# A hybrid attention layer on eight cores: ScalarE's chains of dependent activations are each parted by one activation of other work

## The chip, the cores and the metric

The kernel runs as one program on all 8 cores of one Trainium2 chip, the same program on each with its own share of the data. The metric is the device time in microseconds (us) of the slowest core. Engines are named as in the profile: PE (TensorE), ACT (ScalarE), DVE (VectorE), POOL (GpSimd) and SP (SyncE). Each engine works through its own instructions in the order in which they are written, and waits on semaphores where another engine, or an earlier instruction, has to be done first.

## What is computed

One layer of a decoder for a prompt (4 sequences of 8192 positions, width 1024) and for one new position of each of 128 samples. Cut to what matters here:

```
h = rms_norm(x, norm_gain)
parts = split(h @ w_in)                    # all q, k, v, z and g of every head, one projection
q, k = rms_norm(q), rms_norm(k)            # of each head: x * rsqrt(mean(x*x) + eps) * gain
# mixer A: 3 groups (window, dilation) = (128,1), (512,4), (2048,16), 8 heads
# mixer B: window 128, 8 query heads on 2 kv heads, with a sink in the denominator
p = exp(q k / 8 - slope * distance), o = p v / sum(p)      # in a band of 128 steps
a = merge of the 3 groups by their denominators * silu(z_a)
b = o_b * silu(z_b)
y = x + (sigmoid(g_a) * (a @ w_branch_a) + sigmoid(g_b) * (b @ w_branch_b)) @ w_out
```

## The kernel before

Each core takes 4096 positions of the prompt in two blocks (superblocks) of 2048, each of four windows of 512 positions, and 16 of the samples. Everything is kept transposed: a tile has 128 channels (two heads) as partitions and 512 positions along it.

The work is a list M of units. A unit `norm` is one projection of a q or a k (8 matmuls of 128x512 into one of three PSUM banks), its square (ACT, L1322), the sum of squares over a head (one matmul with a matrix of ones, L1117), then `rsqrt` as two activations, Ln (L1346) and Exp (L1348), on a tile `nl`, and a multiply on DVE that scales the bank by `nl` and frees it (L1495; for half of the q's POOL then reorders the result, L1752). A unit `silu` projects z and computes 1/(1+exp(-z)) by three activations, each of which reads what the last one wrote: Exp (L1336), Ln (L1338), Exp (L1340); DVE multiplies (L1526). A unit `v` is 32 matmuls of 128x128 and a copy on DVE. Between the units stand the attention tiles: `score` (PE L1144, Exp on ACT L1363, mask multiply on DVE L1535), `pv` some tiles later (PE L1164), and `fin` where a head's two halves are done. A `fin` of mixer A adds the groups on DVE (`tt`, L1542), and for the second head ACT takes Ln of the two denominators (L1375, L1376) and Exp of both (L1378), after which POOL multiplies (L1759 and on) and SP stores. A `fin` of mixer B is Ln on ACT (L1386), a copy on DVE (`tt`, L1548), and with the second head one Exp (L1389).

A function `make_order` writes all this out as one list of steps by hand-set rates, and every engine's program goes through the same list and issues its part of each step. It puts the `norm` step of unit u behind matmul 5 of unit u+1:

```
for n in range(u.npe):
    order.append(("mm", u, n))
    if n == 5:
        order += [("norm", v, 0) for v in later]
        later = []
...
order.append(("post", u, 0))
if u.kind == "norm":
    later.append(u)
```

In the step `norm` PE issues L1117, ACT issues Ln and Exp one behind the other, and DVE the multiply. In `post` of a norm unit ACT issues the square, in `post` of a silu unit all three activations. PE waits for the square in L1117 of the next `norm` step, and for the bank of three projections ago at the first matmul of a projection (`s_pj`).

The stages in time: x is normalised, transposed and projected for the part before the core's own positions (to about 200 us), then mixer A of the prompt (to about 1380 us, its first block with the transposes of x), then mixer B (to about 1740 us; in it the pieces of the samples' own rows, whose stores are `sa<-ra`), then the gates, the merge, the output and the samples' attention (to the end). Copies of the caches (`sa<-ca`) are DMAs that are issued on ACT's queue all along.

## Time and profile before

| | us |
|---|---|
| three runs | 2273.93, 2282.02 (median), 2332.05 |
| the profiled execution, its own time | 2275.69 |
| its span, from first to last instruction, slowest core (5) | 2274.1 |
| span of the other cores | 2248.9 to 2271.8 |
| PE busy | 1896.1 (83%) |
| DVE busy | 1248.9 (55%) |
| ACT busy | 1221.5 (54%) |
| POOL busy | 424.6 (19%) |

Times of the sum stand against the profiled execution; 1.6 us lie around its span. Of an engine's busy share one has to ask in which stage it arose: ACT is at 0.6 to 0.9 until 1740 us and at 0.2 or less behind it. The granted clock is a share of full speed, and only the two levels 1.0 (2.4 GHz) and 0.5 (1.2 GHz) occur in this trace, so a mean of 0.92 is a time share of 16% at 1.2 GHz.

### The profile page before, as it was taken

To read this page: it belongs to the slowest core of one execution; us is meant where nothing else is said; L and a number is where in the kernel's file an instruction comes from. 1 tells how busy PE (TensorE), PEld (TensorE's weight loads), DVE (VectorE), ACT (ScalarE), POOL (GpSimd) and SP (SyncE) were. 2 spreads that over 40 slices of the span, in tenths; PEclk is the share of its full clock that TensorE was granted. 3 is DMA by queue.
4 is the path that set the end of the run, shared out by engine and by line. 5 is a ranking of instruction groups with operands and counts; after the bars stand their busy time and mean duration, and the time that the engine had idled before them with its cause. 6 is when DMAs were issued, how large, how long until landed. Compare 5 with 4: busy or idle time off the path is not lost.

```text
span 2274.1 us, 44235 instructions; the slowest of 8 cores (2248.9 to 2274.1 us)
## 1 busy us (share of the span) xinstructions
PE 1896.1 (83%) x14352; PEld 1075.4 (47%) x14352; DVE 1248.9 (55%) x1948; ACT 1221.5 (54%) x2190; POOL 424.6 (19%) x513
## 2 busy tenths in 40 slices
PE   3677776988889888899788887775877999999996
PEld 1454544555546555565355554342433445444442
DVE  3544455455455454545445545674674667766763
ACT  3544565676666666667466666784887211111110
POOL 0132101212122121121211211331222111111111
PEclk8798888999999889999799988998997999999998
DMA  7498644589646794479954696899464588777665
GB/s 174 136 224 219 158 139 135 159 185 194 178 149 163 163 206 142 149 165 188 179 142 156 157 185 136 156 172 173 119 164 117 174 207 232 196 211 200 179 192 146
DMA packets 133134, 387.66 MB, mean 170 GB/s; under 512 B 15392, under 2 KB 87600, under 8 KB 128656
## 3 DMA queue, kind: packets, MB, share of 16 engines
q10 hardware_dynamic: 5680, 178.06, 32.3%
q1 hardware_dynamic: 97024, 119.95, 19.0%
q0 software_dynamic: 30208, 86.82, 18.3%
q8 instruction: 124, 2.03, 0.4%
q14 instruction: 98, 0.80, 0.2%
HBM read 360.08 MB, written 230.06 MB: 260 GB/s over the span
## 4 chain that ended last, share of the span: by engine, by line
PE 55%; ACT 17%; issue 11%; DVE 7%; DMA 7%; ACTq 2%; another core or an unknown queue 0%; POOL 0%; DVEq 0%; SPq 0%; POOLq 0%
PE ps L1106 16%; PE ps L1103 9%; PE ps L1217 8%; PE ps L1164 5%; PE ps L1144 5%; PE ps L1236 4%; ACT nl L1346 3%; PE ps L1249 3%; PE ps L1117 3%; DMA sa<-ra 3%; ACT expt L1363 2%; ACT sq L1322 2%; DVE pt L1535 2%; ACT nl L1338 2%; ACT nl L1336 1%
## 5 line engine op out<-in xcount | busy, mean ns | idle before, releaser
L1106 PE MATMUL ps<-xT,rw 128*128 128x512 bf16 x2368 | 632.2, 402 | 20.5 <-DMA xT<-scr_x 9.8
L1535 DVE TENSOR_TENSOR pt<-expt,mask 128x512 bf16<-128x512 f32 x512 | 386.3, 771 | 245.8 <-ACT expt L1363 229.7
L1106 PEld LDWEIGHTS ps<-xT,rw 128*128 128x128 bf16 x2368 | 236.9, 105 | 257.2 <-issue 69.6
L1363 ACT ACTIVATE expt<-ps 128x512 f32<-128x512 f32 x512 | 295.3, 596 | 78.9 <-PE ps L1144 69.6
L1346 ACT ACTIVATE nl<-ps,epsS 128x512 f32<-128x512 f32 x257 | 175.2, 682 | 165.1 <-PE ps L1117 163.8
L1322 ACT ACTIVATE sq<-ps 128x512 bf16<-128x512 f32 x257 | 149.3, 581 | 194.1 <-PE ps L1106 193.5
L1103 PE MATMUL ps<-rw,xT 128*128 128x128 bf16 x3328 | 238.8, 234 | 10.2 <-issue 10.0
L1103 PEld LDWEIGHTS ps<-rw,xT 128*128 128x128 bf16 x3328 | 227.1, 124 | 19.3 <-issue 13.7
L1117 PE MATMUL ps<-sq,bonesB 128*128 128x512 bf16 x257 | 102.5, 399 | 150.3 <-ACT sq L1322 131.1
L1164 PE MATMUL ps<-pt,rd 128*128 128x128 bf16 (+1 forms) x1280 | 189.2, 279 | 30.4 <-DVE tt L1548 20.9
L1752 POOL COPY ra<-sq 128x512 bf16<-128x512 bf16 x64 | 57.9, 905 | 655.1 <-DVE sq L1495 654.0
L1144 PE MATMUL ps<-ra,rd 64*128 64x128 bf16 (+1 forms) x1280 | 158.8, 239 | 22.4 <-ACT expt L1363 15.6
L1348 ACT ACTIVATE nl<-nl 128x512 f32<-128x512 f32 x257 | 160.5, 624 | 24.5 <-ACT nl L1346 1.2
L1759 POOL TENSOR_TENSOR ld<-ld,ra 128x512 f32<-128x512 f32 x64 | 73.8, 1153 | 486.3 <-ACT ld L1378 252.0
L1217 PE MATMUL ps<-xT,rc 128*128 128x512 bf16 x640 | 155.3, 391 | 7.0 <-ACT nl L1427 4.1
L1436 ACT ACTIVATE rw<-rw 128x8 f32<-128x8 f32 x64 | 13.3, 208 | 259.7 <-DVE rw L1636 259.7
L1164 PEld LDWEIGHTS ps<-pt,rd 128*128 128x128 bf16 x1280 | 102.0, 109 | 91.7 <-issue 75.9
L1144 PEld LDWEIGHTS ps<-ra,rd 64*128 64x128 bf16 x1280 | 78.1, 104 | 137.6 <-issue 127.1
L1249 PE MATMUL ps<-ra,rd 128*128 128x512 bf16 x512 | 122.7, 385 | 6.9 <-DVE ld L1601 6.1
L1236 PE MATMUL ps<-rw,rb 128*128 128x512 bf16 x512 | 121.9, 381 | 6.5 <-DVE rd L1596 6.5
L1117 PEld LDWEIGHTS ps<-sq,bonesB 128*128 128x128 bf16 x257 | 25.7, 100 | 205.9 <-issue 193.9
L1495 DVE SCALAR_TENSOR_TENSOR rd<-ps,qkgS,nl 128x512 bf16<-128x512 f32 (+2 forms) x90 | 65.1, 724 | 97.0 <-ACT nl L1348 92.9
(173 smaller groups left out, 2521.1 us busy)
## 6 DMA issues: line engine op xcount, KB each, us to landing
xT<-scr_x SPq DMA_DIRECT2D x40, 1024.0 KB, 9.3
sa<-ca ACTq DMA_DIRECT2D x32, 1020.0 KB, 8.9
ra<-ca POOLq DMA_DIRECT2D x48, 512.0 KB, 7.3
rw<-win POOLq DMA_DIRECT2D x72, 256.0 KB, 12.0
rb<-x SPq DMA_DIRECT2D x32, 512.0 KB, 5.6
rb<-xh SPq DMA_DIRECT2D x16, 512.0 KB, 8.3
scr_x<-xT POOLq DMA_DIRECT2D x8, 1024.0 KB, 8.5
scr_ab<-ra SPq DMA_DIRECT2D x64, 128.0 KB, 5.5
```

The lines of the kernel that those rows point to most:

```text
L1103: ins = pe.matmul(bank[:, 128 * i:128 * i + 128], lhsT=x_of(u)[:, k, off:off + step * 127 + 1:step], rhs=wt[:, k, :], start=(k == 0), stop ...
L1106: ins = pe.matmul(bank[:, 0:u.ncols], lhsT=wt[:, n, :], rhs=rhs, start=(n == 0), stop=(n == 7))
L1117: pe.matmul(PS[3 + u.st][:, 0:u.ncols], lhsT=bonesB[:, :], rhs=SQ[u.si][:, 0:u.ncols], start=True, stop=True).then_inc(s_nsum, 1)
L1144: ins = pe.matmul(PS[3 + u.st][:, c0:c0 + w], lhsT=kap[rows, :], rhs=qap[rows, :], start=True, stop=True)
L1164: ins = pe.matmul(o(ub), lhsT=vap[:, 0:128] if u.h == 0 else vap[:, 64:192], rhs=PT[u.t % 4][:, c0:c0 + w], start=u.first and i == 0, stop ...
L1217: ins = pe.matmul(PS[u.bank][:, :], lhsT=WG[u.j][:, n, :], rhs=xT[:, n, 512 * u.w:512 * u.w + 512], start=(n == 0), stop=(n == 7))
L1236: ins = pe.matmul(PS[4 + half][:, :], lhsT=(WPA, WPB)[half][:, k, 128 * u.j:128 * u.j + 128], rhs=AB[u.gw % 2][:, 4 * half + k, :], start= ...
L1249: ins = pe.matmul(PS[UA if u.half == 0 else UB][:, :], lhsT=MIX[u.gw % 2][:, n, 128 * u.b:128 * u.b + 128], rhs=WOUT[:, n, 512 * u.half:51 ...
L1322: act.activation(out=SQ[u.si][:, 0:u.ncols], in_=PS[u.bank][:, 0:u.ncols], func=AF.Square).then_inc(s_sq, 1)
L1346: act.activation(out=nl[:, 0:u.ncols], in_=PS[3 + u.st][:, 0:u.ncols], func=AF.Ln, bias=epsS[:, 0:1], scale=1.0).then_inc(s_ln, 1)
L1363: act.activation(out=EXPT[u.t % 3][:, :], in_=PS[3 + u.st][:, :], func=AF.Exp, scale=0.125).then_inc(s_exp, 1)
L1535: dve.tensor_tensor(out=PT[u.t % 4][:, :].rearrange("p (a c) -> p a c", c=256), in0=EXPT[u.t % 3][:, :].rearrange("p (a c) -> p a c", c=25 ...
```

## The change

A new function `spread` goes once through the finished list of steps and takes the last links out of the chains. Exp of a norm becomes a step of its own, `rsq`; the second and third activation of a silu become `silu2` and `silu3`; Exp of the denominators becomes `finx`. A step that is taken out waits in a list `due` and is put back behind the next step in which ACT has an activation (`has_act`), at the latest before matmul 5 of the next unit, and before any step that is not a norm's or a silu's. What DVE and POOL did in `norm`, in `post` of a silu and in the `fin` of a second head (POOL's part) moves with it. PE's and SP's instructions keep their order, and none is added or taken away on any engine.

```
+    def has_act(what, u):
+        if what == "post":
+            return u.kind in ("norm", "silu") or (u.kind == "v" and u.vout is not None)
+        return what in ("score", "kout") or (what == "fin" and (u.kind != "A" or u.h == 1))
+
+    def spread(steps):
+
+        out, due = [], []
+
+        def advance():
+            what, u = due.pop(0)
+            out.append((what, u, 0))
+            if what == "silu2":
+                due.append(("silu3", u))
+
+        for step in steps:
+            what, u, n = step
+            if (what == "mm" and n == 5) or (what == "post" and u.kind not in ("norm", "silu")) or what in ("kout", "piece", "send"):
+                while due:
+                    advance()
+            out.append(step)
+            if has_act(what, u) and due:
+                advance()
+            if what == "norm":
+                due.append(("rsq", u))
+            elif what == "post" and u.kind == "silu":
+                due.append(("silu2", u))
+            elif what == "fin" and u.kind in ("A", "B") and u.h == 1:
+                due.append(("finx", u))
+        while due:
+            advance()
+        return out
+
+    order = spread(make_order())
...
                 act.activation(out=nl[:, :], in_=PS[u.bank][:, :], func=AF.Exp, scale=-1.0).then_inc(s_z1, 1)
+            elif what == "silu2":
+                nl = NL[u.ni]
                 q.wait_ge(s_z1, u.z + 1)
                 act.activation(out=nl[:, :], in_=nl[:, :], func=AF.Ln, bias=oneS[:, 0:1], scale=1.0).then_inc(s_z2, 1)
+            elif what == "silu3":
+                nl = NL[u.ni]
                 q.wait_ge(s_z2, u.z + 1)
                 act.activation(out=nl[:, :], in_=nl[:, :], func=AF.Exp, scale=-1.0).then_inc(s_zr, 1)
...
                 act.activation(out=nl[:, 0:u.ncols], in_=PS[3 + u.st][:, 0:u.ncols], func=AF.Ln, bias=epsS[:, 0:1], scale=1.0).then_inc(s_ln, 1)
+            elif what == "rsq":
+                nl = NL[u.ni]
                 q.wait_ge(s_ln, u.n + 1)
                 act.activation(out=nl[:, 0:u.ncols], in_=nl[:, 0:u.ncols], func=AF.Exp, scale=-0.5).then_inc(s_rn, 1)
...
                 act.activation(out=ld[H1, :], in_=t1[H0, :], func=AF.Ln).then_inc(s_ldl, 1)
-                q.wait_ge(s_ldl, u.ln + 2)
+            elif what == "finx":
+                ld = LD[u.li]
+                q.wait_ge(s_ldl, u.ln + (2 if u.kind == "A" else 1))
                 act.activation(out=ld[:, :], in_=ld[:, :], func=AF.Exp, scale=-1.0).then_inc(s_ldx, 1)
...
-            elif what == "norm":
+            elif what == "rsq":
                 q.wait_ge(d_early, 48)
...
-            elif what == "post" and u.kind == "silu":
+            elif what == "silu3":
                 q.wait_ge(s_zr, u.z + 1)
```

How this moves ACT's instructions shows at two places. The first is in mixer A, at the end of a window (the place at 944 to 952 us of the trace). In the names, `nl` is the tile of a norm's or a silu's chain, `expt` a tile's scores, `ld` the denominators, `tt` the sums of the groups, and `sa<-ca` a cache copy that is only issued there. ACT before:

```order
L1346 ACTIVATE nl<-ps,epsS 128x512
L1348 ACTIVATE nl<-nl 128x512
L1336 ACTIVATE nl<-ps 128x512
L1338 ACTIVATE nl<-nl,oneS 128x512
L1340 ACTIVATE nl<-nl 128x512
L1391 DMA sa<-ca 16x16320
L1363 ACTIVATE expt<-ps 128x512
L1375 ACTIVATE ld<-tt 64x512
L1376 ACTIVATE ld<-tt 64x512
L1378 ACTIVATE ld<-ld 128x512
L1322 ACTIVATE sq<-ps 128x512
```

ACT of the change at the same place (its lines 1385 and 1389 are Ln and Exp of a norm, 1371, 1375 and 1379 the three of the silu, 1404 the scores, 1416, 1417 and 1421 the denominators, 1357 the square):

```order
L1385 ACTIVATE nl<-ps,epsS 128x512
L1371 ACTIVATE nl<-ps 128x512
L1389 ACTIVATE nl<-nl 128x512
L1431 DMA sa<-ca 16x16320
L1404 ACTIVATE expt<-ps 128x512
L1375 ACTIVATE nl<-nl,oneS 128x512
L1416 ACTIVATE ld<-tt 64x512
L1417 ACTIVATE ld<-tt 64x512
L1379 ACTIVATE nl<-nl 128x512
L1421 ACTIVATE ld<-ld 128x512
L1357 ACTIVATE sq<-ps 128x512
```

The scores' Exp stood behind the whole silu and now stands ahead of its second activation; the silu's last one moved behind the two Ln of the denominators. The square is still the last of the eleven. On DVE the same place read, before:

```order
L1495 SCALAR_TENSOR_TENSOR sq<-ps,qkgS,nl 128x512
L1526 TENSOR_TENSOR ra<-ps,nl 128x512
L1535 TENSOR_TENSOR pt<-expt,mask 128x512
L1542 TENSOR_TENSOR tt<-ps,ra 128x512
L1535 TENSOR_TENSOR pt<-expt,mask 128x512
```

and now (1535 scales the q, 1575 is the mask, 1582 the sum `tt`, 1566 the silu's multiply):

```order
L1535 SCALAR_TENSOR_TENSOR sq<-ps,qkgS,nl 128x512
L1575 TENSOR_TENSOR pt<-expt,mask 128x512
L1582 TENSOR_TENSOR tt<-ps,ra 128x512
L1566 TENSOR_TENSOR ra<-ps,nl 128x512
L1575 TENSOR_TENSOR pt<-expt,mask 128x512
```

The silu's multiply moved from ahead of the mask and of `tt` to behind them. The second place is ACT where two norm units follow each other without a tile (before about 200 to 230 us, at the start of the first block), before:

```order
L1346 ACTIVATE nl<-ps,epsS 128x512
L1348 ACTIVATE nl<-nl 128x512
L1322 ACTIVATE sq<-ps 128x512
L1391 DMA sa<-ca 16x16384
L1346 ACTIVATE nl<-ps,epsS 128x512
L1348 ACTIVATE nl<-nl 128x512
```

and in the change:

```order
L1385 ACTIVATE nl<-ps,epsS 128x512
L1357 ACTIVATE sq<-ps 128x512
L1389 ACTIVATE nl<-nl 128x512
L1431 DMA sa<-ca 16x16384
L1385 ACTIVATE nl<-ps,epsS 128x512
L1357 ACTIVATE sq<-ps 128x512
```

The square of the next unit, for which PE waits, moved ahead of the Exp of the last one. Counted over the whole program, Ln of a norm is followed by a square in 116 cases, by a silu's first activation in 64 and still by its own Exp in 77; the silu's second activation is parted from the first in all 64 cases and from the third in 43; Exp of the denominators is parted from their Ln in 27 of 64.

## Rows read from the trace of the kernel before

**Rows 1.** Cores: span and mean granted clock of the slowest one.

```profile
core 5: 2274.1 us, clock 0.919
```

**Rows 2.** Busy time by stage: length, PE, PEld, DVE, ACT, POOL, clock, DMA share, GB/s.

```profile
400.00:1380.00 980.00, 859.54 (x7111) 529.42 (x7109) 488.21 (x717) 645.07 (x1099) 186.03 (x187) 0.92 0.72 168
1380.00:1780.00 400.00, 304.68 (x1958) 147.98 (x1959) 246.53 (x391) 291.35 (x494) 106.64 (x99) 0.89 0.72 153
1780.00:2274.00 494.00, 465.40 (x2911) 224.15 (x2909) 325.06 (x586) 78.38 (x182) 66.02 (x123) 0.97 0.70 191
```

**Rows 3.** PE's waits, 0 to 400 us: total, times, longest.

```profile
PE ps L1117 <- ACT sq L1322: 44.0, 36, 5.0
```

**Rows 4.** PE's waits, 400 to 1380 us.

```profile
PE ps L1117 <- ACT sq L1322: 73.3, 40, 3.6
...
PE ps L1106 <- DVE sq L1495: 6.6, 7, 1.2
PE ps L1106 <- DVE ra L1526: 5.0, 3, 1.7
```

**Rows 5.** Waits of all engines, 1380 to 1780 us.

```profile
DVE ra L1526 <- ACT nl L1340: 34.0, 30, 1.3
...
PE ps L1164 <- DVE tt L1548: 20.9, 18, 1.5
...
PE ps L1117 <- DVE ra L1574: 18.2, 1, 18.2
PE ps L1117 <- ACT sq L1322: 13.7, 17, 2.7
```

**Rows 6.** ACT's groups: busy, mean ns of one, idle before it.

```profile
L1363 ACT ACTIVATE expt<-ps 128x512 f32<-128x512 f32 x512 | 295.3, 596 | 78.9 <-PE ps L1144 69.6 <-DVE pt L1535 3.7 <-issue 0.3
...
L1348 ACT ACTIVATE nl<-nl 128x512 f32<-128x512 f32 x257 | 160.5, 624 | 24.5 <-ACT nl L1346 1.2
```

**Rows 7.** Timeline, two norm units in a row: start, length, what, idle before.

```profile
220.15 0.69 ACT L1346 ACTIVATE nl<-ps,epsS 128x512 f32<-128x512 f32 x1 [0.78 <-PE ps L1117]
220.93 0.63 ACT L1348 ACTIVATE nl<-nl 128x512 f32<-128x512 f32 x1
221.46 0.58 ACT L1322 ACTIVATE sq<-ps 128x512 bf16<-128x512 f32 x1
...
222.29 0.38 PE L1117 MATMUL ps<-sq,bonesB 128*128 128x512 bf16 x1 [0.57 <-ACT sq L1322]
```

**Rows 8.** Timeline, end of a window of mixer A.

```profile
943.83 0.69 ACT L1346 ACTIVATE nl<-ps,epsS 128x512 f32<-128x512 f32 x1 [0.43 <-PE ps L1117]
...
946.63 0.63 ACT L1340 ACTIVATE nl<-nl 128x512 f32<-128x512 f32 x1
...
947.43 0.69 DVE L1526 TENSOR_TENSOR ra<-ps,nl 128x512 bf16<-128x512 f32 x1 [1.34 <-ACT nl L1340]
...
948.69 0.68 DVE L1542 TENSOR_TENSOR tt<-ps,ra 128x512 f32<-128x512 f32 x1
949.53 0.63 ACT L1375 ACTIVATE ld<-tt 64x512 f32<-64x512 f32 x1 [1.61 <-DVE tt L1542]
...
951.43 0.58 ACT L1322 ACTIVATE sq<-ps 128x512 bf16<-128x512 f32 x1
...
952.26 0.58 PE L1117 MATMUL ps<-sq,bonesB 128*128 128x512 bf16 x1 [3.58 <-ACT sq L1322]
```

**Rows 9.** Busy time around that place, columns as in Rows 2.

```profile
940.00:950.00 10.00, 8.69 (x52) 4.15 (x49) 4.85 (x8) 6.51 (x11) 0.65 (x1) 1.00 0.32 107
950.00:960.00 10.00, 7.74 (x30) 3.55 (x31) 3.44 (x5) 5.94 (x11) 3.83 (x3) 0.66 0.28 82
```

**Rows 10.** The stretch of Rows 7: length, PE busy, clock, DMA share, GB/s.

```profile
220.00:240.00 20.00, 16.94 (x148) 1.00 0.93 181
```

**Rows 11.** Chain that ended last, 1380 to 1720 us: its longest pieces.

```profile
1525.83 23.12 DMA sa<-ra
1550.47 39.80 DMA sa<-ra
```

More of the change, by code:

```diff
@@ L917, in make_order @@
         return order
-    order = make_order()
+    def has_act(what, u):
[27 more added lines that the diff above has]
+    order = spread(make_order())
     count = {}
@@ L1043, in build_program @@
             piece_at[u] = uses
+    pj_order = [u.p for what, u, n in order if what in ("rsq", "silu3") or (what == "post" and u.kind in ("v", "sproj"))]
+    assert pj_order == list(range(len(pj_order)))
     NPJ, NF, NFA, NG, NM, NO = count["p"], count["f"], sum(f.kind == "A" for t in A if (f := t.fin) is not None), count["g"], count["m"], count["o"]
@@ L1386, in scalar_program @@
                 act.activation(out=ld[R, :], in_=PS[ub][X, :], func=AF.Ln, bias=skW[X, u.c:u.c + 1]).then_inc(s_ldl, 1)
-                if u.h == 1:
-                    q.wait_ge(s_ldl, u.ln + 1)
-                    act.activation(out=ld[:, :], in_=ld[:, :], func=AF.Exp, scale=-1.0).then_inc(s_ldx, 1)
             elif what == "bulk":
@@ L1744, in gpsimd_program @@
                 keep_halo(u)
-            elif what == "norm":
+            elif what == "rsq":
                 if u.step:
@@ L1753, in gpsimd_program @@
                 keep_halo(u)
-            elif what == "fin" and u.kind in ("A", "B") and u.h == 1:
+            elif what == "finx":
                 ld, a = LD[u.li], AS[u.ai]
```

## The prediction

> **What bounds the kernel now.** I read the cores first: the slowest core's span is 2274.1 us at a mean granted clock of 0.919 [rows 1], with 1.6 us around it in the profiled execution (2275.69). Then the stages, to see where PE is not full and ACT is [rows 2]. From 1780 us on PE is busy 465 of 494 us and ACT 78: the change has next to nothing there and I cost it at nothing. In mixer A (400 to 1380 us) PE is busy 860 of 980 us, so 120 us are idle, and the clock is 0.92: with only two levels that is 16% of 980, 157 us, at 1.2 GHz. In mixer B PE is busy 305 of 400 us and ACT 291, the densest stage for ACT.
>
> Who ends PE's idle time comes next, from the waits. In A it is one line above all: L1117, the matmul of ones, waits for ACT's square, 73.3 us in 40 waits, the longest 3.6 [rows 4]; before 400 us the same pair has 44.0 us [rows 3]; in B 13.7 us, beside 20.9 us in which `pv` (L1164) waits for the copy `tt` that frees its bank [rows 5]. So PE is the bound, and it loses time where ACT's in-order queue brings the square late. ACT isn't full at these places, it is late: its chain is made of activations that wait for each other and for DVE.
>
> **The price of a dependent link.** Look at starts, not lengths [rows 7]: Ln starts at 220.15 and takes 0.69, Exp on its result starts 0.78 later; the independent square behind Exp starts 0.53 later although Exp takes 0.63. So an independent successor starts 0.10 us before the end, a dependent one 0.09 us after it; parting a link gives ACT back 0.19 us. The group of Exp shows the second half alone: 24.5 us idle before 257, 0.095 each [rows 6]. Of the 449 links (257 of norms, 128 of silus, 64 of denominators) 180, 107 and 27 are parted, 314 in all: 314 x 0.19 = 60 us of ACT's time. That isn't the gain, since most of it lies beside PE's work.
>
> The Trainium skill, page ScalarE: Activation LUTs, section What ACT_TABLE_LOAD costs, has back-to-back ACTIVATEs overlapping by about 93 ns. The 0.10 us of the row agrees with it. By the page's figure alone a link would give back half of what the rows say, and the term for B below would be 6 us less.
>
> **Term 1, norm units in a row: -7 us.** Before, ACT has Ln, Exp, square between one L1117 and the next: 0.78 + 0.53 + 0.58, and PE waits 0.57 at each [rows 7]. Now Exp stands behind the square, which then starts about 0.60 behind Ln, not 1.31: 0.7 us earlier. The wait of 0.57 goes. There are seven such steps from 214 to 230 us (4 us), and of the 44.0 us before 400 [rows 3] four more are of this form with 0.6 to 1.8 us each (3 us). The other 25 of these waits stand behind the statistics of x (three activations that the change doesn't part or move), and stay.
>
> **Term 2, the late squares of mixer A: -23 us.** A window's end shows the mechanism [rows 8]. The silu's last Exp starts at 946.63; DVE's multiply for it holds the queue until 948.1, then the mask, then `tt` at 948.69, and only then can ACT take the Ln of the denominators (949.53). Two Ln and an Exp later comes the square (951.43), and PE has stood for 3.58 us. In the new order I lay the same durations: Ln 943.83, silu's first 944.43, Exp of the norm 944.9, scores' Exp 945.45, silu's second 945.95. DVE scales the q to 946.45, masks to 947.1 and has `tt` at 947.7; Ln of the denominators 947.85, the second 948.5, silu's third 949.05, Exp of the denominators 949.6, square 950.1. That is 1.3 us earlier, and the stall falls from 3.6 to about 2.3. Where the last activations before the square are Ln and Exp of a norm, Exp leaves the path (0.7 us), and a parted Exp of denominators gives 0.2 and the earlier mask about 0.3 more: 0.7 to 1.2 us. Stalls of 1.9 to 3.6 us of this kind number 21 between 413 and 1360 us (the first and the last; together 63 of the 73.3 us). 21 x 1.1 = 23 us; the ends are 21 x 0.7 = 15 and, if they go whole, 63.
>
> **Term 3, the clock: -20 us.** Around this stall the clock is 1.00 in the ten microseconds that hold none of it but the start, and 0.66 in the next ten [rows 9]: 6.8 us at 1.2 GHz begin at the stall. Of the 21 stalls 20 have such a fall right behind them, about 105 us of the 157 in all. While the clock is low a matmul takes twice as long, so falls cost up to half their length, 52 us. Will a stall of 2 us still bring one? Seven stalls of 0.57 in 16 us did not (clock 1.00 [rows 10]); those of 2.6 and more nearly always did; about 2 us lies between. I take that 2 in 5 of this cost goes: 20 us. The ends are 0 and 52.
>
> **Term 4, mixer B: -14 us.** Per pair of a q and a silu (32 of them) four links are chained, and 3 to 4 are parted, some 0.7 us of a cycle of about 8.3. There ACT is near full, but PE's own work is close behind (16 matmuls at 0.24, L1117, four tiles at 0.65, a quarter of a k and a v: 7.7 us), so no more than 0.6 can go. The order helps in the same amount: DVE stands 34.0 us in the silu's multiply, and 20.9 us of PE's wait for `tt` are behind it [rows 5]; the multiply now comes after `tt`. 32 x 0.6 = 19 us, but not in the 65 us from 1525.8 to 1590.3: two stores of the samples' rows, 23.12 and 39.80 us, one behind the other, set the time there, and PE's wait of 18.2 us for them [rows 11, 5] would only grow. That takes 8 pairs out: 14 us. Ends 5 and 20.
>
> **Term 5, what comes later: +4 us.** Every parted Exp of a norm, and with it the multiply that frees the projection's bank, is later by the activation put in, 0.5 us; a silu's by 0.3 to 1.3. Waiting behind that are the first matmul of the third projection on, on DVE the mask of the tile behind the multiply (it needs its own scores' Exp anyway, which comes no later), and the POOL copy of a reordered q, whose tiles start a unit later. The bank is waited for in 7 + 3 cases in A, 11.6 us [rows 4]; each grows by about 0.4. POOL's multiplies with the denominators come one activation later and nothing but their store is behind them. The DMA issues on ACT's queue are passed by one activation at most, nothing. Nothing is added to SP's order or PE's.
>
> **Sum.** -7 - 23 - 20 - 14 + 4 = -60 us against 2276, which is 2216 us. The profiled execution and the two lower runs of three lie within 8 us of each other; against the middle of them (2277) I give 2217.
>
> **Rivals.** *The falls of the clock stay.* Terms 1, 2, 4 and 5 alone: -40, so 2236. For it: every one of these stalls still has some 2 us. Against: the 0.57 us stalls at full clock. The Trainium skill, page TensorE: Matmul & The Clock Gate, section A second HAM failure mode, has short idles between groups of matmuls that bring the clock down again and again; by that rule this rival holds, and [rows 10] speak against it. *Nearly all falls go.* If the shortened stalls bring none, term 3 is 45 to 52 us, and the pull of each low stretch on ACT's schedule goes too: 2180 to 2195. *Something else comes in its place.* The stalls are cut at the square, but the next wait on the same path (`tt` on DVE, the scores' Exp, the x tiles' DMAs in the two or three places where PE already waits for them) takes half of the gain back: 2250 to 2265. For it: ACT's Ln of the denominators still waits for `tt`, 1.61 us at the place shown [rows 8]. *Slower: the banks starve.* The place is the first matmul of a projection, which waits for the multiply of three projections ago. The price is 180 x 0.5 + 64 x 1.3 = 173 us if PE waited for each. At 60 us, a third of them, the gain is eaten; above that it is slower; with two thirds (115 us) it is 2331. Against it: only 10 such waits in 980 us [rows 4], since a whole projection of about 2 us and mostly tiles stand between. *That the change doesn't do what it says* is out for the silu and most norms by the order; 77 norm links stay chained and are counted as such.
>
> **How the numbers follow.** The forecast (2200 to 2234) 0.45; the falls stay (2234 to 2248) 0.2; nearly all go (2175 to 2200) 0.18; something in its place (2248 to 2270) 0.12; slower 0.05. The likeliest is the forecast, 2217. Leaving out slower and the far ends of the others, 2178 to 2260 holds eight in ten. About 2% is what a measurement of this kernel can tell from no change, 46 us, so below 2236 counts as faster: 0.45 + 0.18 + a third of 0.2 = 0.69; slower beyond 2% 0.04; the rest, 0.27, within.
>
> **What would show it.** L1117's wait for the square in A falls from 73 us to about 50 (term 2 with the small ones), and the row of seven 0.57 us waits is empty (term 1). ACT's idle before the Exp of a norm falls from 24.5 us to below 10. The mean clock of A rises from 0.92 to about 0.94 (term 3); if it stays, the first rival holds. In B `pv`'s wait for `tt` falls from 20.9 to a few us, and the wait behind the stores stays or grows. If L1106 and L1103 waited for L1535 or L1566 of the new kernel by tens of us, the banks starve. What would make the prediction wrong above all is the clock, whose falls I price from a handful of stalls, and DVE's order, if `tt` turns out to be late for another reason than the silu's multiply.

## The result, and the profile after

The changed kernel takes 2244.81 us in its profiled execution and 2252.29 and 2256.20 us in two others, against 2269.3 to 2282.02 us before: a ratio of 0.9891 with a 95% interval of 0.9854 to 0.9929. It is faster by 1.1%, some 25 us, where 60 were forecast; the interval lies clear of 1, but the gain is under the 2% that the prediction took for the least that can be told. All times and ratios here are of runs in which neither half of the chip was slowed. The slowest core is now core 3.

```profile
core 3: 2243.2 us, clock 0.923
```

First what answers to the steps. The norm units of [rows 7] read, in the timeline of the changed kernel (start, length, what, idle before):

```profile
218.91 0.69 ACT L1385 ACTIVATE nl<-ps,epsS 128x512 f32<-128x512 f32 x1 [0.26 <-PE ps L1152]
219.49 0.59 ACT L1357 ACTIVATE sq<-ps 128x512 bf16<-128x512 f32 x1
...
219.97 0.63 ACT L1389 ACTIVATE nl<-nl 128x512 f32<-128x512 f32 x1
...
220.94 0.38 PE L1152 MATMUL ps<-sq,bonesB 128*128 128x512 bf16 x1
```

The square starts 0.58 us behind Ln, Exp another 0.48 behind the square, and the matmul of ones (L1117 before, L1152 now) has no wait. The place of [rows 8] is this:

```profile
951.04 0.68 DVE L1582 TENSOR_TENSOR tt<-ps,ra 128x512 f32<-128x512 f32 x1
951.87 0.63 ACT L1416 ACTIVATE ld<-tt 64x512 f32<-64x512 f32 x1 [1.11 <-DVE tt L1582]
...
953.97 0.69 DVE L1566 TENSOR_TENSOR ra<-ps,nl 128x512 bf16<-128x512 f32 x1 [2.25 <-ACT nl L1379]
954.23 0.58 ACT L1357 ACTIVATE sq<-ps 128x512 bf16<-128x512 f32 x1
...
955.05 0.38 PE L1152 MATMUL ps<-sq,bonesB 128*128 128x512 bf16 x1 [2.22 <-ACT sq L1357]
```

`tt` comes ahead of the silu's multiply, not behind it, and the stall is 2.22 us (forecast: 2.3; before 3.58). The group of the norm's Exp, with its idle time of 24.5 us in [rows 6], is now:

```profile
L1389 ACT ACTIVATE nl<-nl 128x512 f32<-128x512 f32 x257 | 161.5, 628 | 7.7 <-ACT nl L1385 0.8
```

Then TensorE's waits by stage (total, times, longest), which answer to [rows 3 to 5]. Before 400 us:

```profile
PE ps L1152 <- ACT sq L1357: 37.2, 27, 5.5
PE ps L1141 <- DMA rw<-win: 10.1, 1, 10.1
```

Mixer A, 400 to 1370 us:

```profile
PE ps L1152 <- ACT sq L1357: 43.2, 23, 2.7
PE ps L1141 <- DMA xT<-scr_x: 34.4, 3, 17.5
PE ps L1161 <- DVE rb L1535: 10.8, 11, 1.3
...
PE ps L1141 <- DVE sq L1535: 8.7, 7, 1.6
PE ps L1141 <- DVE raw L1569: 8.0, 6, 2.1
```

Mixer B, 1370 to 1760 us:

```profile
PE ps L1179 <- DVE ra L1614: 25.8, 2, 25.5
PE ps L1152 <- ACT sq L1357: 17.7, 13, 2.6
...
PE ps L1252 <- DVE ra L1566: 5.5, 1, 5.5
PE ps L1199 <- DVE tt L1588: 4.5, 6, 1.0
```

The waits that the change aims at shrank: the square's in A from 73.3 to 43.2 us, `tt`'s in B from 20.9 to 4.5. But other rows are new or larger. The projection (L1141) waits 34.4 us for the x tiles' loads (`xT`); the transposes of the keys that are kept (L1161) wait 10.8 us for a scaling that comes behind a parted Exp; weights' loads (`rw`) cost 10.1 us, and the samples' rows in B 25.8 instead of 18.2. The eight cores say the same: all idle time of TensorE is some 350 to 372 us on each, 363 to 386 before; the waits for the square fell from 110-134 to 94-99 us, those for x tiles rose from 0-10 to 9-35, those for weights from 5-9 to 7-22, those behind the rows' stores from 20-23 to 26-32. In the mean of the cores the square's waits lost 31 us, and these three gained 32. By the busy times of the stages (columns as in [rows 2]) the clock of A on the slowest core went from 0.92 to 0.94, and B's stayed:

```profile
400.00:1370.00 970.00, 843.24 (x7206) 520.62 (x7206) 488.61 (x727) 628.64 (x1108) 195.04 (x190) 0.94 0.76 171
1370.00:1760.00 390.00, 305.75 (x1996) 149.52 (x1997) 240.42 (x399) 279.40 (x488) 105.85 (x99) 0.89 0.64 157
1760.00:2243.00 483.00, 456.20 (x2871) 219.93 (x2868) 320.61 (x578) 77.81 (x181) 65.47 (x122) 0.98 0.67 195
```

One of the new waits in the timeline: SP asks for an x tile of 1 MB, and TensorE stands until it has landed, 58.2 us after its issue. On core 3 of the kernel before the same load was issued at 773.1 us and took 5.6, and the next one took 40.3.

```profile
769.61 0.52 SPq L1882 DMA_DIRECT2D xT<-scr_x  x1
```

```profile
828.01 2.72 PE L1141 MATMUL ps<-xT,rw 128*128 128x512 bf16 x6 [17.51 <-DMA xT<-scr_x]
```

What the DMA engines do meanwhile is in the last columns of a busy table (clock, DMA share, GB/s), here of the changed kernel's core 3 around two slow loads:

```profile
770.00:828.00 58.00, 34.83 (x257) 20.11 (x256) 25.66 (x34) 29.62 (x55) 14.99 (x17) 0.83 0.94 173
...
1080.00:1135.00 55.00, 37.71 (x257) 21.00 (x256) 24.72 (x34) 29.15 (x53) 15.60 (x15) 0.83 0.98 188
```

and of the kernel before, core 3:

```profile
770.00:828.00 58.00, 51.79 (x337) 27.92 (x336) 31.19 (x42) 41.21 (x72) 16.31 (x19) 0.88 0.92 169
...
1080.00:1135.00 55.00, 47.55 (x415) 30.62 (x414) 29.76 (x41) 31.03 (x54) 14.29 (x13) 0.94 1.01 187
```

The 16 engines were full in these stretches already, and the kernel before just got by. One queue holds a third of their time, ACT's, with the copies of cached rows from `ca` to `sa` (L1431), which nothing in the program waits for before the end:

```profile
q10 hardware_dynamic: 5680, 178.06, 32.8%
q1 hardware_dynamic: 97024, 119.95, 19.8%
q0 software_dynamic: 30208, 86.82, 17.7%
```

That gives **theory T**: the changed order is worth the 60 us, and slow transfers, above all while the copies run, take more than half of it back. Its rival, **theory O**, is that the order itself is worth 25 us and the rest was never there.

### The profile page after: what moved, and what is told of

It reads as the page before. It is cut to its first block, busy times and chain, and to the rows that moved or that the text cites. A ratio compares the mean times of both kernels' runs of the same rounds, so it can differ in the third digit from the quotient of the medians.

```text
span 2243.2 us, 44235 instructions; the slowest of 8 cores (2224.5 to 2243.2 us)
## 1 busy us (share of the span) xinstructions
PE 1866.2 (83%) x14352; PEld 1059.9 (47%) x14352; DVE 1232.4 (55%) x1948; ACT 1187.6 (53%) x2190; POOL 432.6 (19%) x513
## 3 DMA queue, kind: packets, MB, share of 16 engines
q10 hardware_dynamic: 5680, 178.06, 32.8%
## 4 chain that ended last, share of the span: by engine, by line
PE 60%; ACT 11%; issue 9%; DVE 8%; DMA 8%; ACTq 1%; another core or an unknown queue 1%; POOL 0%; DVEq 0%; SPq 0%; POOLq 0%
PE ps L1141 19%; PE ps L1252 9%; PE ps L1138 8%; PE ps L1199 6%; PE ps L1179 5%; PE ps L1271 5%; PE ps L1284 4%; PE ps L1152 2%; DMA rw<-win 2%; DMA sa<-ra 2%; ACT nl L1385 2%; DVE pt L1575 2%; DMA xT<-scr_x 2%; ACT expt L1404 2%; ACT sq L1357 1%
## 5 line engine op out<-in xcount | busy, mean ns | idle before, releaser
L1141 PE MATMUL ps<-xT,rw 128*128 128x512 bf16 x2368 | 629.3, 401 | 52.5 <-DMA xT<-scr_x 34.4
L1575 DVE TENSOR_TENSOR pt<-expt,mask 128x512 bf16<-128x512 f32 x512 | 379.1, 756 | 228.8 <-ACT expt L1404 207.7
L1141 PEld LDWEIGHTS ps<-xT,rw 128*128 128x128 bf16 x2368 | 235.7, 104 | 291.4 <-issue 100.0
L1138 PE MATMUL ps<-rw,xT 128*128 128x128 bf16 x3328 | 224.0, 226 | 12.4 <-issue 11.0
L1138 PEld LDWEIGHTS ps<-rw,xT 128*128 128x128 bf16 x3328 | 212.7, 121 | 20.7 <-issue 14.5
L1792 POOL COPY ra<-sq 128x512 bf16<-128x512 bf16 x64 | 67.1, 1048 | 650.2 <-DVE sq L1535 575.7
L1179 PE MATMUL ps<-ra,rd 64*128 64x128 bf16 (+1 forms) x1280 | 157.1, 237 | 38.5 <-DVE ra L1614 25.8
L1152 PE MATMUL ps<-sq,bonesB 128*128 128x512 bf16 x257 | 99.0, 385 | 101.4 <-ACT sq L1357 98.2
L1535 DVE SCALAR_TENSOR_TENSOR sq<-ps,qkgS,nl 128x512 bf16<-128x512 f32 x64 | 48.1, 751 | 121.9 <-ACT nl L1389 121.8
```

The costliest lines, as they stand in the source:

```text
L1138: ins = pe.matmul(bank[:, 128 * i:128 * i + 128], lhsT=x_of(u)[:, k, off:off + step * 127 + 1:step], rhs=wt[:, k, :], start=(k == 0), stop ...
L1141: ins = pe.matmul(bank[:, 0:u.ncols], lhsT=wt[:, n, :], rhs=rhs, start=(n == 0), stop=(n == 7))
L1179: ins = pe.matmul(PS[3 + u.st][:, c0:c0 + w], lhsT=kap[rows, :], rhs=qap[rows, :], start=True, stop=True)
L1575: dve.tensor_tensor(out=PT[u.t % 4][:, :].rearrange("p (a c) -> p a c", c=256), in0=EXPT[u.t % 3][:, :].rearrange("p (a c) -> p a c", c=25 ...
```

## The experiments

**Copies away, in both kernels.** Only the copy of `cb` stays; the cached rows of `sa` are not moved.

```
     RCOPY.append((cb_d[:, 1:128, :]...
+    RCOPY = RCOPY[-1:]
```

> The order of before, with all but one of the 177 cache copies (sa<-ca) left out, so the sample caches are not written. It is the base for the next run. PE's waits for transfers of before (xT 0 to 10 us, rw 5 to 9 us, the sample rows' stores 18 to 23 us) should nearly go: 2225 to 2250 us under either theory.

> The changed order with the same copies left out. Theory T (transfers took the gain back): without the copies the changed order gains what the prediction summed, 45 to 60 us against the run before_nocopy, and PE waits for transfers under 10 us. Rival O (the gain is lost in the order: later Exps make PE wait for kout transposes, banks and raw copies): the gap to before_nocopy stays near the 24 us measured with the copies.

Before without copies 2215.39 to 2217.64 us, ratio 0.975 (0.9731 to 0.9769) to the kernel before; the changed kernel 2150.22 and 2150.54, ratio 0.9459 (0.9436 to 0.9482). Between the two lie 66 us, 3.0%, where the copies leave 25. The first lies below its expected 2225 to 2250 us, and the gap above its 45 to 60. The copies cost the kernel before some 57 us and the changed one some 102. Where the gain arises is seen from marks in the traces, the starts of the 35th, 60th, 225th and last square; they part the span in five (us, mean of the eight cores of the profiled executions; "next" lies between the start and mixer A):

| | start | next | mixer A | mixer B | last stage |
|---|---|---|---|---|---|
| before | 239 | 206 | 997 | 273 | 544 |
| after | 233 | 209 | 981 | 265 | 546 |
| before, no copies | 240 | 198 | 979 | 251 | 542 |
| after, no copies | 233 | 198 | 934 | 237 | 541 |

Without copies the change gives -7, 0, -45, -14 and -1 us, with them -6, +3, -16, -8 and +2. The waits for the square in A (core 3) go from

```profile
PE ps L1118 <- ACT sq L1323: 78.1, 43, 3.6
```

to

```profile
PE ps L1153 <- ACT sq L1358: 47.7, 26, 3.0
```

and no x tile is waited for on any core of either kernel; the long wait behind the rows' stores in B is gone. The stretch of the slow load has the engines a quarter full (changed kernel, no copies, core 3):

```profile
770.00:828.00 58.00, 49.02 (x457) 31.42 (x457) 31.03 (x45) 37.13 (x67) 19.72 (x17) 0.98 0.24 52
```

Theory O is out: the same order gives 66 us when the copies are gone. Which of the loads and stores that the copies slow takes how much isn't shown by this pair.

**Which links carry it.** Without copies, only the norm's Exp parted, or only the silus and the denominators.

```
-                due.append(("silu2", u))
+                out.extend([("silu2", u, 0), ("silu3", u, 0)])
-                due.append(("finx", u))
+                out.append(("finx", u, 0))
```

This is the edit for the norm alone; for the rest alone `out.append(("rsq", u, 0))` takes the place of `due.append(("rsq", u))`.

> No cache copies (but one). Only Exp of the norms is taken out of its chain, silus and denominators stay chained. By the prediction's terms: all of term 1 (7 us), two thirds of term 2 with its clock, a quarter of term 4: 30 to 40 us under before_nocopy's 2217, 2177 to 2187 us. Rival: the silu's place behind the mask carries most, then 2195 to 2210 us.

> No cache copies (but one). Only the silus' and denominators' links are taken out, norms stay chained. By the prediction's terms: a third of term 2 with its clock, most of term 4: 20 to 30 us under 2217, 2187 to 2197 us. If the two parts add up, the two gains sum to 65 us; if one frees what the other needs too, they sum to less.

The norm alone: 2157.05 and 2158.6 us (one more of 2181.46), -59 us against 2216, where 30 to 40 were expected. The rest alone: 2200.23 to 2216.99 us, 0 to -16 by the slowest core. But that core is always one of cores 4 to 7, of which some have a clock of 0.921 to 0.929 in each of these runs; cores 0 to 3 have 0.931 to 0.939 and end at 2179 to 2193 us. On cores 0 to 3 of the profiled executions the mean span is 2212 us before, 2187 with the rest alone, 2153 with the norm alone and 2141 with all: -24 (20 to 30 were expected), -59 and -71. So the two parts overlap, and the norm's is by far the larger. By the marks B has its 14 us with the norm alone too (237 us), and 11 with the rest alone (240). Mixer A is 945 us with the norm alone, 934 with all.

The waits say which link does what. TensorE's wait for `tt` in B (core 3, 1370 to 1690 us, 20.7 us in 18 waits before) is, with the norm alone and with the rest alone:

```profile
PE ps L1200 <- DVE tt L1589: 17.6, 17, 1.2
```

```profile
PE ps L1200 <- DVE tt L1589: 4.4, 6, 1.0
```

and its wait for the square in A (core 3, 400 to 1370 us, 75.2 us in 42 waits before), in the same order:

```profile
PE ps L1153 <- ACT sq L1358: 49.1, 24, 3.1
```

```profile
PE ps L1153 <- ACT sq L1358: 72.3, 42, 3.5
```

The norm's Exp alone takes away about as much of the square's wait as the whole change (47.7 us are left with all). The silus and denominators take `tt`'s wait away, but B gains its 14 us without that.

With the copies back the norm alone (expected in the last text of the group on where the copies stand) is at 2249.95 to 2259.07, ratio 0.9915 (0.9886 to 0.9944), the changed kernel's own level within the intervals: with the copies, no gain of the rest can be told.

**Is it the length of the copies' pieces?** Most copies are made of 16 pieces of 64 KB, which take some 4 us each on an engine and up to 8. First one row per piece:

```
-                o = 16 if nr % 16 == 0 else (15 if nr % 15 == 0 else 1)
+                o = nr
```

> The order of before, everything computed; each cache copy is described in rows of 4 KB instead of 64 KB. Theory T with large descriptors as its cause (a 64 KB descriptor keeps an engine from the 1 KB packets of SP's queue): the slow xT loads (up to 58 us) fall under 20 us; before had little to lose, so -5 to -20 us. Rival B (plain bandwidth): no load gets faster, 0 to +10 us.

> The changed order with the same 4 KB rows, everything computed. Theory T with large descriptors: PE's waits for xT, rw and the rows' stores (40 to 70 us by core) mostly go, 2200 to 2225 us, 25 to 45 us under the change. Rival B (bandwidth): within 10 us of the change's 2254. Rival O: a few us from the stores alone.

The edit did nothing to the transfers: the traces still have 64 KB pieces and the same 5680 packets, so neighbouring rows were joined. So the two are repeats, with 2277.76 and 2280.23 us for the kernel before and 2241.73 to 2247.44 us, ratio 0.9869 (0.9849 to 0.989), for the changed one. Then half rows, which can't be joined:

```
+                    for c0 in (0, 512):
+                        RCOPY.append((ca_d[g][n, r:r + nr, c0:c0 + 512], sa_d[g][n, r - 1:r - 1 + nr, c0:c0 + 512]))
```

> The changed order, everything computed; a cache copy takes half the columns of twice the rows, so that a descriptor can't be larger than 2 KB (the 4 KB rows were joined to 64 KB again). If 64 KB descriptors hold up the small packets of the loads: the slow xT loads of up to 58 us fall under 25 us and the time to 2205 to 2230 us. If it is plain bandwidth, or small rows are slower for the engines: 2250 to 2290 us.

2290.77 to 2312.4 us, ratio 1.0116 (1.0037 to 1.0195). The x tiles' waits fell to 0-15 us, the rows' to 7-18, and I first took that for the shorter pieces. But the loads didn't get faster: the longest of each core take 48 to 60 us, where under 25 were expected, and the median of an x tile on the slowest core is

```profile
xT<-scr_x SPq DMA_DIRECT2D x40, 1024.0 KB, 22.2
```

against, in the changed kernel,

```profile
xT<-scr_x SPq DMA_DIRECT2D x40, 1024.0 KB, 10.5
```

TensorE seems to have come late to them, since ACT stood in issuing (78.8 us in 30 waits before the scores' Exp on core 3) and the copies took more of the engines:

```profile
q10 hardware_dynamic: 90480, 178.06, 38.5%
```

Alternate groups of two or four rows give 8 or 16 KB pieces:

```
+                nr = min(512, (L - r) // 4 * 4) or L - r
+                s, d = [t.rearrange("(i two j) c -> two i (j c)", two=2, j=2) for t in (...)]
+                RCOPY += [(s[0], d[0]), (s[1], d[1])]
```

> The changed kernel with each copy of cache rows laid out as 128 pieces of 8 KB that lie 16 KB apart, two such copies interleaved, in place of 16 pieces of 64 KB: the same bytes, and eight times the pieces instead of sixteen or more. If the 64 KB pieces are what stretches the loads of mixer A (theory T), the waits of TensorE for the x tiles fall from 34 us to under 15, the waits for the stores of the key and value rows from 26 to under 18, and the time to 2190-2235 us, unless ScalarE stands in issuing the copies as in the run with 2 KB pieces (79 us of idle time before the scores' Exp); with a quarter of that run's pieces it should stand there under 25 us. If any number of small pieces costs more than it gives, 2260-2300 us, with waits of ScalarE for issue as before.

> As the kernel with 8 KB pieces, but 64 pieces of 16 KB for each copy. If a piece's length sets how long a load waits behind it, this lies between the changed kernel (2254 us) and the one with 8 KB pieces: loads of x tiles of at most 15-20 us where 64 KB pieces gave 35-58, and 2200-2245 us, with next to no waits of ScalarE for issue. If the share of the DMA engines that the copies take is what counts and not the piece, 2250-2260 us and the same x waits as with 64 KB pieces.

> The kernel before with its copies in 8 KB pieces. Theory T (the changed order gains some 60 us that slow loads take back) expects the changed kernel with 8 KB pieces to lie 35-60 us below this one, against 25 us with 64 KB pieces, and this one to lie at 2240-2270 us, since its own x waits are small (10 us) and its stores' waits 23 us. The rival, that the changed order is worth 25 us whatever the transfers do, expects 20-30 us between the two.

4146 to 4175 us with 8 KB, 4142 to 4179 for the kernel before with 8 KB, 2269.27 to 2284.12 with 16 KB (0.9999, 0.9975 to 1.0023). All three missed. In 64 of the copies of 8 KB I had made 127 pieces and in 32 more 31, and by the packets' times one piece was under way alone for 2806 us (core 4); with 16 KB there were 63 in these copies, and exactly nine pieces were under way for 205 us, against 24 in the changed kernel (core 7). The Trainium skill, page DMA: Bandwidth & Descriptors, section Why a DMA increments its semaphore by 16 and not by 1, has a transfer run on the largest number of engines up to 16 that divides its outer size, which is one for 127. By that rule it would be nine for 63; both traces agree. What ACT does then (idle before the scores' Exp, core 3 of the changed kernel with 8 KB):

```profile
ACT expt L1406 <- issue: 1491.0, 73, 41.7
```

The same with 128, 112, 64, 48 or 16 pieces in a copy, the odd rows in a small copy of their own:

```
-                nr = min(512, (L - r) // 4 * 4) or L - r
+                nr = min(512, (L - r) // 64 * 64)
```

> The changed kernel with the copies of cache rows in 8 KB pieces, as before, but each copy of a number of pieces that the 16 engines can share evenly (128, 112 or 16, in place of 127). If the length of a piece is what makes the loads slow, the x tiles' waits are under 15 us, the rows' stores under 18 us, and the time 2190-2235 us. If the copies' share of the engines is, the waits and the time stay at the changed kernel's (20-40 us, 25-30 us, 2244-2256 us). Should eight copies' worth of pieces still hold ScalarE up in issuing, its wait before the scores' Exp is over 20 us and the time over 2250 us.

> The same with 16 KB pieces (64, 48 or 16 in a copy, in place of 63). By the length of a piece: between the run with 8 KB and the changed kernel, 2200-2245 us, x waits of 8-25 us. By the share of the engines: 2244-2256 us, x waits of 20-40 us.

> The kernel before with the same 8 KB pieces. If the slow loads took the gain back and short pieces cure them, the changed kernel with 8 KB lies 40-60 us below this one (copies away: 66 us) and this one at 2240-2270 us. If the copies take the gain back in whatever form they come, the difference stays at 20-30 us.

8 KB: 2261.96 to 2282.53 us, 1.0004 (0.9976 to 1.0032). 16 KB: 2265.48 to 2271.04, 0.9985 (0.997 to 0.9999). The kernel before with 8 KB: 2311.58 to 2321.09, 1.0201 (1.0164 to 1.0237). The two changed kernels missed the ranges for either theory, and their waits for x tiles are 37 to 65 us (8 KB) and 30 to 43 us (16 KB) on the cores, those behind the rows' stores 36 to 44. The kernel before with 8 KB is above its 2240 to 2270 us too; only the difference of the two, 44 us, lies in an expected range. So the length of the pieces doesn't explain the slow loads; that the number of copies grew with it, from 176 to 288 and 256, is not separated from it. The Trainium skill, the same page, section Queues, rings and completion order, has each engine take turns between its queues packet by packet. From that one would expect short pieces to let a load through sooner, and the traces don't show it. With an eighth of the length (core 3 of the changed kernel with 8 KB, mixer A) the waits are longer,

```profile
PE ps L1146 <- DMA xT<-scr_x: 64.5, 5, 25.6
```

one load took 66.2 us, and the copies took a little more of the engines (34.9%). The order is worth 1.9% (44 us) at 8 KB by the slowest core, another amount again than 25 and 66. Part of that is the choice of the core: with 8 KB the kernel before waits 44 to 46 us for the rows' stores on cores 1, 3, 5 and 7 and at most 20 on the others, and the mean of the eight spans differs by 32 us only (27 with 64 KB, 67 without copies).

**Where the copies stand.** No copies in the second half of each of mixer A's four passes (its last superblock), and 0.35 instead of 0.25 for each unit of the last stage; later, fewer in mixer B (0.4) with 0.3 in the last stage, or 0.1 in the last stage.

```
     for u in M[n_halo:n_job]:
+        if u.copyw and u.quiet:
+            u.copyw = 0
```

```
+        if u.copyw and u.ck is not None and u.ck[0] == "b":
+            u.copyw = 0.4
```

> The changed order, everything computed; no cache copy is issued with the norm, v and silu units of a block's second half of mixer A (where the weight loads, the k and v stores and the slow xT loads fall), and the other stretches take a third more each, the last stage 40% more. Theory T (copies collide with loads in those stretches): PE's waits for xT fall from 8 to 35 us to under 10, total 2215 to 2240 us. Rival: the collisions only move to the start of mixer A (rw) and to mixer B (the rows' stores): 2245 to 2270 us.

> The changed kernel with the copies of mixer B's units thinned to 0.4 of their number (some 18 fewer there) and those of the last stage raised by a fifth: about 7 more in mixer A, 7 more in the last stage. If a copy's price depends on the stage (30 us for 33 copies in mixer B, 53 us for some 118 in mixer A, next to nothing in the last), mixer B shrinks by 12-18 us, mixer A grows by 3-5, the last stage by 0-5, and the time is 2235-2250 us. If it is the number of bytes moved that counts and no place is cheaper, the time is that of the changed kernel (2244-2256 us). If more copies in the last stage are dear, as the run with none in the last super-block hinted (33 us more for some ten copies), 2255-2275 us.

> The changed kernel with 0.1 instead of 0.25 of a copy for each unit of the last stage: some 12 copies fewer there, and 10 more spread over the mixers. By the stages' prices the last stage gains nothing and the mixers lose 5-10 us: 2250-2265 us. If the last stage is sensitive to the copies, it gains 15-25 us and the time is 2230-2245 us.

> Only the Exp of the norm is parted from its Ln; silus and denominators stay as before, copies as in the changed kernel. Without copies this part was worth 59 of 66 us. If the copies take back the same share of every part's gain, 2252-2262 us, that is 3-6 us above the changed kernel. If what the copies leave is a fixed floor under any order that is faster than it, the time equals the changed kernel's within 3 us.

All three that move copies lose, and miss what was expected of them but for the last range of the second: 2328.75 to 2346.51 us, 1.0288 (1.0227 to 1.0349); 2267.58 to 2286.19, 1.001 (0.9984 to 1.0036); 2269.61 to 2274.96, 1.0003 (0.9985 to 1.0022). By the marks (copies issued, us; each from one profiled execution, the mean of its cores):

| | next | mixer A | mixer B | last stage |
|---|---|---|---|---|
| after | 17, 209 | 106, 981 | 25, 265 | 25, 546 |
| fewer in B | 19, 213 | 111, 1008 | 10, 253 | 33, 547 |
| fewer in the last | 19, 216 | 116, 1002 | 26, 268 | 12, 539 |
| none in A's end | 17, 222 | 75, 987 | 33, 290 | 47, 585 |

Fifteen copies fewer gave B 12 us, 8 more cost the last stage 1, but 5 and 10 more in A cost 27 and 21 us: 2 to 5 us each, about what a copy takes of all 16 engines (32.8% of 2243 us over 177 copies, 4.2 us). That would fit A being bound by its transfers, but isn't proof of it, as the price isn't flat: with 31 copies fewer there A got no shorter (weights' loads took the place of the x tiles, with 15 to 42 us of waits in A on the cores), and 22 more cost the last stage 39 us. Which load meets which burst seems to count too.

**The new wait of the transposes.** The Exp stays chained in units whose keys are transposed.

```
-            if what == "norm":
+            if what == "norm" and u.kout is not None:
+                out.append(("rsq", u, 0))
+            elif what == "norm":
```

> The changed kernel with the Exp of the norm left next to its Ln in the units whose keys are transposed afterwards; the other norms, the silus and the denominators stay parted. The wait of the transposes for the scaled keys (10.8 us in 11 waits, new in the changed kernel) should be gone or under 3 us. If that wait is a cost of its own, the time is 5-10 us below the changed kernel's (2244-2249 us); if the transfers set the end (theory T), the time is the same within 4 us and the idle time of TensorE shows up before loads instead.

2248.1 to 2257.96 us, 0.9885 (0.9852 to 0.9919): the changed kernel's time. The wait of 10.8 us fell to 2.2 to 3.2 on the cores, and x tiles' waits are 25-44 us on them instead of 9-35. With the loads as slow as they are, that wait costs nothing, as T had it.

No version that computes everything beats the changed kernel.

## Why the prediction was too large

The forecast was 60 us and the gain is 25. The step that failed is term 5 and the sum over it. Term 5 lists what waits behind the later Exps (banks, masks, POOL's copies), puts the DMA issues at nothing, and has no entry for the loads and stores that an earlier TensorE has to wait for; the sum then adds gains of TensorE and ACT as if transfers had room. Measured in the mean of the eight cores, TensorE waits 15 us more for x tiles, 9 more for weights and 8 more behind the rows' stores, which is as much as the square's waits lost. Without the copies the whole change gives 66 us. Only term 4 kept a wait for stores out of its gain.

The rival "something else comes in its place" named the x tiles' loads, beside `tt` and the scores' Exp, and had 0.12; its 2250 to 2265 holds the result. What the prediction brought forward for it was a wait for `tt`, and that isn't what took the gain back. The result is also in the range given, near its upper end, which speaks for the width of that range and not for the sum. The loads should have been weighed: the DMA share of 0.72 stood in [rows 2], and in A's full stretches it was 0.92 to 1.01 (core 3 of the kernel before).

- **Term 1** (-7) was right: -7 without copies, -6 with them. The wait before 400 us went from 44.0 to 37.2.
- **Term 2** (-23) came to -30 as a wait (73.3 to 43.2), with the stall shown at 2.22 us. The stalls of up to 3.6 are now of up to 2.7.
- **Term 3** (-20) came to less than half: the time at 1.2 GHz between 400 and 1380 us went from 135 to 119 us in the mean of the cores, worth 8 us (5 by the marks); the 157 us of the forecast come from the rounded 0.92, core 5 of the kernel before has 148. The clock of the slowest core rose as forecast, 0.92 to 0.94, but it is another core. In stalls for loads the clock falls too: on core 3 it is low for 20.5 us from 812 us on, where TensorE stands until 828 us. Without copies the term was all there: the mean clock goes from 0.929 to 0.941, so with two levels 314 of 2210 us are at 1.2 GHz before and 253 of 2143 after, and half of the difference is 30 us over the whole span, 26 of it in A. The place of [rows 9] has 0.78 now in 950 to 960, so a stall of 2.2 us still brings a fall:

```profile
950.00:960.00 10.00, 7.78 (x38) 3.59 (x36) 5.80 (x9) 6.92 (x13) 4.70 (x4) 0.78 0.57 164
```

  The Trainium skill, page TensorE: Matmul & The Clock Gate, section A second HAM failure mode, which the first rival drew on, has short idles bring the clock down; this row agrees with it. At the place of [rows 7] no idle is left that could.
- **Term 4** (-14): -14 without copies, with them -8. The number is right and its reasons in part: `tt`'s wait fell as forecast, but the norm's Exp alone brings the 14 us with that wait still at 17.6, so the order on DVE, which the term held to be of use in the same amount, isn't what carries it. That the rows' stores would set the time in B and TensorE's wait for them grow was right:

```profile
1508.84 42.61 DMA sa<-ra
```

  The chain's piece of 39.80 us in [rows 11] became one of 42.61. What I missed is that these stores are slow because of the copies: without the copies B has no such wait.
- **Term 5** (+4) was too small in what it lists, too: in A the transposes alone wait 8.9 us more and the bank `raw` (of the samples' projections, which DVE copies out) 5.3. Before (core 5) they read

```profile
PE ps L1106 <- DVE raw L1529: 2.7, 6, 0.6
PE ps L1126 <- DVE rb L1495: 1.9, 7, 0.4
```

  Leaving out the transposes' part moved the time by nothing, since loads filled it.
- The split by links was off: terms 2 and 4 lay a third of A's gain and most of B's on silus, denominators and `tt`, and parting the norm's Exp alone gives 59 of 66 us, all of the square's part in A and all 14 us of B. That the whole without copies (66) lies so near the 60 is in part luck, as misses of the split cancel.

What stays open is why the gain is 25, 44 or 66 us with 64 KB pieces, 8 KB pieces and none: that the copies take it is shown, but the collisions of loads and copies weren't priced one by one.

## What to carry to other kernels

Before adding up gains on the compute engines, read the DMA share in the stretches where the gain lies, at 50 us and not by stage: here it was 0.92 to 1.01 where the new waits for loads arose, against 0.72 for the stage. The cheap test is to take the background transfers out of both kernels; the pair tells what the order is worth and what the transfers take. A copy that nobody waits for is still paid for by those who share its engines: 57 us here before the change and 102 after it. And part the links one kind at a time: a sum can come near with the gain laid on the wrong link.

## What the runs showed of the hardware

- Copies between DRAM tensors of 127 pieces ran one piece at a time (about 0.3 us each, 2806 us in all), the kernel took 4147 us instead of 2252, and ACT stood up to 41.7 us in issuing before a scores' Exp.
- One row per piece, of neighbouring rows, is joined to 64 KB pieces again: 5680 packets on the copies' queue either way.
- The same 178 MB took 30.2 to 32.8% of the 16 engines' span in pieces of 64 KB (four executions), 31.8% (63 in a copy) and 35.0% (64 in a copy) at 16 KB, 34.9% at 8 KB and 38.5% at 2 KB.
- A load of 1 MB that takes 5.5 to 22 us in the changed kernel without copies takes up to 51 to 65 us, by core, with them.
- A dependent activation starts 0.09 us after its predecessor's end and an independent one 0.10 to 0.11 us before it, in both kernels; the idle time before 257 norm Exps of 24.5 us fell to 7.7 with 180 of them parted, as 77 x 0.095 = 7.3 would have it.
